# Three joined changes in a hybrid decoder step: stacked heads in the gated recurrence and turned own-block products of the sparse compression

**Profile.** The page is one execution under the profiler, slowest core; times in us unless marked ns, Lnnn a source line. Parts: engine busy times, 40 slices in busy tenths (PEclk is TensorE's granted clock), DMA queues, the critical chain, the costliest instruction groups (busy, mean ns, idle before and its releaser), DMA issues. The chain is left out here.

```text
span 2909.5 us, 45308 instructions
## 1 busy us (share of the span) xinstructions
PE 2451.6 (84%) x17958; PEld 2191.1 (75%) x17958; DVE 1513.4 (52%) x2533; ACT 1063.3 (37%) x1922; POOL 37.1 (1%) x24
## 2 busy tenths in 40 slices
PE   6998678999693776869998954889998997688998
PEld 6886546999681676349997944589998885548998
DVE  3352655654655642776545454476454343636645
ACT  3221434543343221035434422065344212525533
POOL 0000000000000000000000031000000000000000
PEclk9799788999896887579999977599999797889999
DMA  6521554555231001025553500345545442374552
GB/s 230 197 79 62 203 184 162 163 164 159 83 121 45 6 2 34 15 77 160 166 162 115 167 0 1 123 142 164 163 131 187 137 140 76 128 261 140 163 165 89
DMA packets 108978, 361.07 MB, mean 124 GB/s; under 512 B 12772, under 2 KB 13668, under 8 KB 105188
## 3 DMA queue, kind: packets, MB, share of 16 engines
q1 hardware_dynamic: 106468, 354.02, 37.5%
q10 hardware_dynamic: 2304, 4.20, 0.4%
HBM read 346.20 MB, written 28.61 MB: 129 GB/s over the span
## 5 line engine op out<-in xcount | busy, mean ns | idle before, releaser
L301 PE MATMUL bank<-uh,parts 128*128 128x288 f32 x1856 | 554.4, 299 | 30.2 <-DVE ul L355 30.2
L593 DVE TENSOR_TENSOR parts<-ring,parts 128x1024 fp32r<-128x1024 f32 x328 | 401.2, 1225 | 337.8 <-ACT parts L523 337.8
L302 PE MATMUL bank<-ul,parts 128*128 128x288 f32 x1856 | 550.4, 297 | 0.0
L303 PE MATMUL bank<-uh,parts 128*128 128x288 f32 x1856 | 548.4, 295 | 0.0
L523 ACT ACTIVATE parts<-ring 128x1024 fp32r<-128x1024 f32 x328 | 345.7, 1058 | 492.6 <-issue 241.8
L301 PE MATMUL bank<-hidden_high,parts 128*128 128x288 f32 x1280 | 382.7, 299 | 34.3 <-DVE hidden_low L647 34.3
L302 PE MATMUL bank<-hidden_low,parts 128*128 128x288 f32 x1280 | 380.7, 297 | 0.0
L303 PE MATMUL bank<-hidden_high,parts 128*128 128x288 f32 x1280 | 379.3, 296 | 0.0
L301 PEld LDWEIGHTS bank<-uh,parts 128*128 128x128 f32 x1856 | 350.7, 189 | 31.9 <-DVE ul L355 31.5
L303 PEld LDWEIGHTS bank<-uh,parts 128*128 128x128 f32 x1856 | 352.3, 190 | 0.0
L302 PEld LDWEIGHTS bank<-ul,parts 128*128 128x128 f32 x1856 | 351.3, 189 | 0.4
(11 more groups left out here) (489 smaller groups left out, 3734.0 us busy)
## 6 DMA issues: line engine op xcount, KB each, us to landing
ring<-in_wts SPq DMA_DIRECT2D x428, 512.0 KB, 3.5
xp<-in_cmp SPq DMA_DIRECT2D x112, 256.0 KB, 3.0
raw<-in_slc SPq DMA_DIRECT2D x64, 256.0 KB, 4.0
shared<-in_slc SPq DMA_DIRECT2D x64, 256.0 KB, 3.8
out_win_out<-in_win SPq DMA_DIRECT2D x16, 1016.0 KB
raw<-in_winT SPq DMA_DIRECT2D x8, 1024.0 KB, 7.6
shared<-in_winT SPq DMA_DIRECT2D x8, 1024.0 KB, 7.9
w<-in_w SPq DMA_DIRECT2D x2, 2048.0 KB, 8.1
```

Of the source, the lines that this page charges most:

```text
L301: pe.matmul(out, wh, src_h(k), start=(start and k == 0), stop=False)
L302: pe.matmul(out, wh, src_l(k), start=False, stop=False)
L303: mm = pe.matmul(out, wl, src_h(k), start=False, stop=(stop and k == 7))
L593: dve.tensor_tensor(parts[:, n % NHIGH, 1, :], ring(ch, first + n), parts[:, n % NHIGH, 0, :].bitcast(F32), ALU.subtract).then_inc(s["spli ...
```

**Timings so far.**

| what | us |
|---|---|
| median of 3 runs | 2911.34 (2908.99 to 2914.06) |
| profiled execution | 2911.28 (span 2909.5) |
| TensorE matmul busy | 2451.6 (84%) |
| TensorE weight load busy | 2191.1 (75%) |
| VectorE busy | 1513.4 (52%) |
| ScalarE busy | 1063.3 (37%) |
| GpSimd busy | 37.1 (1%) |
| mean granted clock of TensorE | 0.871 of full speed |

**Computes.**

```python
def nsa_compress(cmp_rows, pe, w1, w2, g_kc):
    B, T = cmp_rows.shape[:2]
    nc = T // CMP_BLOCK
    blk = cmp_rows[:, :nc * CMP_BLOCK].reshape(B, nc, CMP_BLOCK, 2, NSA_KV_HEADS, NSA_HEAD_DIM)
    blk = blk + jnp.transpose(pe, (1, 0, 2))[None, None, :, :, None, :]
    flat = jnp.transpose(blk, (0, 1, 3, 4, 2, 5)).reshape(B, nc, 2, NSA_KV_HEADS, CMP_BLOCK * NSA_HEAD_DIM)
    hid = jax.nn.gelu(jnp.einsum('bnekf,efm->bnekm', flat, w1))
    out = jnp.einsum('bnekm,emd->bnekd', hid, w2)
    return rmsnorm(out[:, :, 0], g_kc), out[:, :, 1]
```

```python
def hgrn2_scan(S0, q, k, v, log_f):
    B, T, H, DK = q.shape
    DV = v.shape[-1]
    c = math.gcd(T, HGRN_CHUNK)
    n = T // c
    chunks = lambda t: jnp.transpose(t.reshape(B, n, c, H, t.shape[-1]), (1, 0, 3, 2, 4))
    tri = jnp.tril(jnp.ones((c, c), dtype=bool))[:, :, None]

    def step(S, inp):
        qc, kc, vc, gc = inp
        b = jnp.cumsum(gc, axis=2)
        o = jnp.einsum('bhtd,bhdv->bhtv', qc * jnp.exp(b), S)
        rel = b[:, :, :, None, :] - b[:, :, None, :, :]
        dec = jnp.where(tri, jnp.exp(jnp.where(tri, rel, 0.0)), 0.0)
        att = jnp.einsum('bhtd,bhtsd,bhsd->bhts', qc, dec, kc)
        o = o + jnp.einsum('bhts,bhsv->bhtv', att, vc)
        bl = b[:, :, -1:]
        S = jnp.exp(bl[:, :, 0])[..., None] * S + jnp.einsum('bhsd,bhsv->bhdv', kc * jnp.exp(bl - b), vc)
        return S, o

    S, o = lax.scan(step, S0, (chunks(q), chunks(k), chunks(v), chunks(log_f)))
    return S, jnp.transpose(o, (1, 0, 3, 2, 4)).reshape(B, T, H, DV)
```

**Patch.** In HGRN2 the sample tokens of four heads are stacked on the 128 partitions. The read-out becomes, for each head, two products with the head's 32 query tokens as the stationary operand and the state moving, 512 columns each; the four heads of a group write four partition ranges of the same bank. VectorE keeps each sequence's own part with a mask and sums it, and a product with the identity turns the result. The updates read four partition ranges in the same way. ScalarE decays the odd heads and GpSimd the even ones, all eight states are loaded in earlier phases, and the wait for the stores moves to the next phase. In the compression, the gathered rows of the prompt become the stationary operand and the weights move, 256 columns each, with keys and values in two partition ranges; four transposes turn the result back. The gathering moves to the end of the projection phase, and the rest of the hidden weights is loaded before the pages. The sample attention of the sparse layers is the same text in both kernels: the diff holds no edit of it.

```diff
+        att4 = sb("att4", [P, 2, P])
+        S0 = sb("S0", [P, 4, DB * P])
+        flat = lambda x: x[:, :, :].rearrange("p h t -> p (h t)")
+        state = lambda h: S0[:, h, :] if h < 4 else flat((k, b)[h // 2 - 2])[:, (h % 2) * DB * P:(h % 2 + 1) * DB * P]
+        four = lambda x, g: x[:, 4 * g:4 * g + 4, SEQ:N]
+        ks, vs, KDs = (sb(x, [P, HG, NS]) for x in ("ks", "vs", "KDs"))
+        side = lambda x, g: x[:, 4 * g:4 * g + 4, :].rearrange("p h t -> p (h t)")
...
+            @s["block"].sync
+            def _(sp):
+                for h in range(4):
+                    sp.dma_start(state(h), dram["hgrn_s0"][0, :, h, :]).then_inc(ch.states_loaded[0], 16)
...
-                        for h in range(HG):
-                            mm = pe.matmul(ch.bank[4][0:NS, h * NS:(h + 1) * NS], kk[:, h, SEQ:N], qq[:, h, SEQ:N],
-                                           start=True, stop=True)
+                        for g4 in range(2):
+                            mm = pe.matmul(ch.bank[4][:, g4 * P:(g4 + 1) * P], side(KDs if r else ks, g4), four(qq, g4), start=True, stop=True)
...
+        vm = [flat(t)[:, 0:DB * P] for t in (t1, t2)]
...
+                for g4 in range(2):
+                    step(dve.tensor_tensor(vm[g4].rearrange("p (b v) -> p b v", b=DB), tok4[:, 2 + g4, :].unsqueeze(1).broadcast_to((P, DB, P)),
+                                           ch.c("batch").unsqueeze(2).broadcast_to((P, DB, P)), ALU.mult))
...
+        spread = [flat(KD)[:, g4 * DB * P:(g4 + 1) * DB * P] for g4 in range(2)]
+        gathered = flat(KD)[:, 2 * DB * P:].rearrange("p (g d) -> p g d", g=2)
+        own = [slice(NS * j, NS * j + NS) for j in range(4)]
+        sets = [(g4, f) for g4 in range(2) for f in range(2)]
+        with Phase(nc, "wide_done gathered o_done o_copied u_done scaled_even scaled_odd added dve") as s:
             @s["block"].sync
             def _(sp):
-                for j in range(4):
-                    sp.dma_start(S0[:, j, :], dram["hgrn_s0"][0, :, j, :]).then_inc(loaded[j], 16)
-                sp.dma_start(dram["hgrn_p"], S1[:, :]).then_inc(s["prompt_stored"], 16)
+                sp.dma_start(dram["hgrn_p"], S1[:, :]).then_inc(ch.states_stored, 16)
                 for h in range(HG):
-                    sp.wait_ge(s["added"], 2 * (h + 1))
-                    sp.dma_start(dram["hgrn_s"][h // 4, :, h % 4, :], S0[:, h % 4, :]).then_inc(s["stored"], 16)
-                    if h < 4:
-                        sp.wait_ge(s["stored"], 16 * (h + 1))
-                        sp.dma_start(S0[:, h, :], dram["hgrn_s0"][1, :, h, :]).then_inc(loaded[h], 16)
-                sp.wait_ge(s["prompt_stored"], 16)
-                sp.wait_ge(s["stored"], 16 * HG)
+                    sp.wait_ge(s["added"], 8 * (h // 4) + 4 + h % 4 + 1)
+                    sp.dma_start(dram["hgrn_s"][h // 4, :, h % 4, :], state(h)).then_inc(ch.states_stored, 16)
+
+            @s["block"].tensor
+            def _(pe):
+                def update(n):
+                    g4, f = sets[n]
+                    for j in range(4):
+                        if n >= 2:
+                            pe.wait_ge(s["added"], 4 * (n - 2) + j + 1)
+                        pe.matmul(ch.bank[4 * ((n + 1) % 2) + j][:, :], tok4[own[j], g4, :], vm[g4][own[j], f * 512:(f + 1) * 512],
+                                  start=True, stop=True).then_inc(s["u_done"], 1)
+
+                for g4 in range(2):
+                    pe.wait_ge(ch.states_loaded[g4], 16 * 4)
+                    for f in range(2):
+                        for j in range(4):
+                            mm = pe.matmul(ch.bank[2 * g4 + f][own[j], :], QD[:, 4 * g4 + j, SEQ:N], state(4 * g4 + j)[:, f * 512:(f + 1) * 512],
+                                           start=True, stop=True)
+                    mm.then_inc(s["wide_done"], 1)
+                update(0)
+                pe.wait_ge(s["gathered"], 2)
+                for g4 in range(2):
+                    out = ch.bank[0][:, g4 * P:(g4 + 1) * P]
+                    pe.matmul(out, tok4[:, 2 + g4, :], att4[:, g4, :], start=True, stop=False)
+                    mm = pe.matmul(out, gathered[:, g4, :], ch.c("ident"), start=False, stop=True)
+                mm.then_inc(s["o_done"], 1)
+                pe.wait_ge(s["o_copied"], 1)
+                for n in range(1, len(sets)):
+                    update(n)
+
+            @s["block"].scalar
+            def _(act):
+                def scale(h):
+                    act.wait_ge(s["wide_done"], h // 4 + 1)
+                    for b_ in range(DB):
+                        part = state(h)[:, b_ * P:(b_ + 1) * P]
+                        ins = act.activation(part, part, ACT.Copy, scale=ebl[:, h, 2 + b_:3 + b_])
+                    ins.then_inc(s["scaled_odd"], 1)
+
+                scale(1)
+                act.wait_ge(s["o_done"], 1)
+                act.activation(o[:, :, SEQ:N], ch.bank[0][:, 0:HG * NS].rearrange("p (h t) -> p h t", h=HG), ACT.Copy).then_inc(s["o_copied"], 1)
+                for h in range(3, HG, 2):
+                    scale(h)
+                act.wait_ge(s["o_copied"], 1)
+
+            @s["block"].gpsimd
+            def _(pool):
+                for h in range(0, HG, 2):
+                    pool.wait_ge(s["wide_done"], h // 4 + 1)
+                    st = state(h).rearrange("p (b v) -> p b v", b=DB)
+                    pool.tensor_tensor(st, st, ebl[:, h, 2:].unsqueeze(2).broadcast_to((P, DB, P)), ALU.mult).then_inc(s["scaled_even"], 1)
 
             @s["block"].vector
             def _(dve):
                 step = Steps(dve, s["dve"])
-
-                def mask(h):
-
-                    if h >= 2:
-                        dve.wait_ge(s["u_done"], h - 1)
-                    dve.tensor_tensor(vm[h % 2].rearrange("p (b v) -> p b v", b=DB),
-                                      vtok[0:NS, 2, h * P:(h + 1) * P].unsqueeze(1).broadcast_to((NS, DB, P)),
-                                      ch.c("batch", NS).unsqueeze(2).broadcast_to((NS, DB, P)), ALU.mult).then_inc(s["masked"], 1)
-
-                mask(0)
-                for h in range(HG):
-                    if h + 1 < HG:
-                        mask(h + 1)
-                    dve.wait_ge(loaded[h % 4], 16 * (h // 4 + 1))
-                    dve.wait_ge(s["o_done"], h + 1)
-                    st = S0[:, h % 4, :].rearrange("p (b v) -> p b v", b=DB)
-                    step(dve.tensor_tensor(st, st, ebl[:, h, 2:].unsqueeze(2).broadcast_to((P, DB, P)), ALU.mult))
-                    dve.wait_ge(s["u_done"], h + 1)
+                for g4 in range(2):
+                    dve.wait_ge(s["wide_done"], g4 + 1)
                     for f in range(2):
-                        part = S0[:, h % 4, f * 512:(f + 1) * 512]
-                        step(dve.tensor_tensor(part, part, ch.bank[2 * (h % 2) + f][:, :], ALU.add), s["added"])
-
-            @s["block"].tensor
-            def _(pe):
-                for h in range(HG):
-                    pe.wait_ge(loaded[h % 4], 16 * (h // 4 + 1))
-                    out = ch.bank[4][:, h * NS:(h + 1) * NS]
-                    cols = slice(h * P, (h + 1) * P)
-                    pe.matmul(out, vtok[0:NS, 2, cols], atts[:, h * NS:(h + 1) * NS], start=True, stop=False, skip_group_check=True)
-                    for b_ in range(DB):
-                        mm = pe.matmul(ch.bank[4][:, h * NS + DT * b_:h * NS + DT * (b_ + 1)],
-                                       S0[:, h % 4, b_ * P:(b_ + 1) * P], QD[:, h, SEQ + DT * b_:SEQ + DT * (b_ + 1)],
-                                       start=False, stop=(b_ == DB - 1), skip_group_check=True)
-                    mm.then_inc(s["o_done"], 1)
-                    pe.wait_ge(s["masked"], h + 1)
-                    if h >= 2:
-                        pe.wait_ge(s["added"], 2 * (h - 1))
-                    for f in range(2):
-                        mm = pe.matmul(ch.bank[2 * (h % 2) + f][:, :], ktok[0:NS, 2, cols], vm[h % 2][:, f * 512:(f + 1) * 512],
-                                       start=True, stop=True)
-                    mm.then_inc(s["u_done"], 1)
-
-            @s["block"].scalar
-            def _(act):
-                act.wait_ge(s["o_done"], HG)
-                act.activation(o[:, :, SEQ:N], ch.bank[4][:, 0:HG * NS].rearrange("p (h t) -> p h t", h=HG), ACT.Copy).then_inc(s["o_copied"], 1)
-                act.wait_ge(s["o_copied"], 1)
+                        ins = dve.tensor_tensor(spread[g4][:, f * 512:(f + 1) * 512].rearrange("p (b v) -> p b v", b=4),
+                                                ch.bank[2 * g4 + f][:, :].rearrange("p (b v) -> p b v", b=4),
+                                                ch.c("batch")[:, 4 * f:4 * f + 4].unsqueeze(2).broadcast_to((P, 4, P)), ALU.mult)
+                    step(ins)
+                    step(dve.tensor_reduce(gathered[:, g4, :].unsqueeze(2), spread[g4].rearrange("p (b v) -> p v b", b=DB), AX.X, ALU.add), s["gathered"])
```

(98 more changed lines are left out.)

79 lines of the change are left out of this document (37 added, 42 removed).

**Effect.** New time over old: 0.9746, so faster.

| kernel | median us | lowest to highest | runs |
|---|---|---|---|
| before | 2910.29 | 2908.99 to 2914.06 | 4 |
| changed | 2835.38 | 2833.64 to 2840.24 | 4 |

The ratio is 0.9746, with a 95% interval from 0.9733 to 0.9758: 74.9 us faster. In the profiled executions the span went from 2909.5 to 2832.3 us, 77.2 us less. The same instructions found in both traces show where. When layer 2's recurrence begins, the changed kernel is 19.0 us ahead, nearly all from layer 0's compression (1.3 us were there before that began). In the recurrence it gains 45.2 us more (64.2 us ahead behind its last phase), and the last 13.0 us come in layer 3.

What follows compares the result with a forecast made beforehand. TensorE was taken to set the pace in both changed places, with the pages then limiting the compression. From 2911 us, 40 for the compression and 33 for the recurrence were subtracted: 2838 us, range 2806 to 2866.

Steps and rivals of the forecast that it cites:

- its two causes: TensorE sets the pace in the compression, 40 us gained over two layers, and in HGRN2's last phase, 33 us gained.
- the price of the wide form: HGRN2's last phase: 16 wide read-outs and 16 updates of 512 columns, serially at 1.89 us each, take 60 us.
- partial overlap: HGRN2's last phase: the four partition ranges overlap in part, giving a phase of about 38 us, 33 us gained.
- GpSimd's decay: HGRN2's last phase: unpriced, it could hold the additions up.
- the way to a slower end: Ranges do not overlap, GpSimd's decay delays additions, pages eat the compression's gain: 2925 us; chance of slower 0.02.
- The 20 us a layer: Compression: gain counted for each layer once the pages become the limit, 40 us in all.
- 43 us of own products: Compression before: each layer's 64 own-block products take two passes, 128 weight loads of 0.333 us.
- 6 us of gathering: Compression before: TensorE idles about 6 us a layer ahead of the own products for VectorE's gathering.
- 30 us for the pages: Compression after: first chunk of 4 MB with 1.2 MB of weights needs about 30 us at 170 GB/s.

**Why the prediction was right, and which terms were not.**

Forecast were 2838 us, between 2806 and 2866; measured were 2835.4 us. The direction and its two causes hold, but that the sum is so near is luck: two errors of about 10 us cancelled in it. The recurrence gave 45 us where 33 were forecast, the compression 32 us where 40 were.

**Main cause.** Stacking the heads took the last phase of the recurrence from 72.2 to 28.1 us, 44 of the 77 us by which the span fell. The phase was bound by TensorE at half clock (busy 60.2 of 65.8 us), and the change removed that work: over the whole phase TensorE was busy 61.6 us before and 16.3 us after. With only the read-out put back to 64 products of 4 columns, the kernel took 2856.5 us, 21.1 us more, and the phase 48.8 us. The read-out is thus the largest single piece, about 21 us of the phase. Of the other 23.5 us (72.2 down to 48.8), some 5 us are the wait for the states at its start (5.0 us before, 1.0 us after) and the one at its end (5.5 us before the first eviction of the next phase, 4.2 us after); about 18 us are left for the updates and what went with them, which no longer go head by head through TensorE and VectorE. This rest is a subtraction and was not isolated; TensorE's updates alone took 30 us before (eight times 3.78) and 8.7 us with the read-out put back.

**The term that was off in the recurrence** was the price of the wide form. The forecast held that the same columns, one after the other, would take 60 us again, at 1.89 us for a product of 512 columns, unless partition ranges overlapped or the clock rose; it counted on partial overlap and gave the clock no term of its own. With all heads forced onto one partition range, read-outs and updates took 37 us (15.3 us from 1797.94 to 1813.3 us for the read-outs, then 3.7 and 17.9 us for the updates), and the kernel 2848.6 us, 13.2 us more than the changed one. The price of 1.89 us was one at half clock, read among narrow products. The granted clock was 1.00 in the second half of the wide serial read-outs and 0.50 throughout the old phase, although TensorE was busy in both. So most of the gain did not need the overlap that the forecast counted on: without it 29 of the phase's 44 us remain, and the overlap brought some 13 to 15 us, from runs that spread over 11 us.

**Overlap of partition ranges** was forecast as partial, and is nearly complete for the read-outs: 16 passes of 512 columns took 1.90 us on four ranges and 7.0 us on one, a factor of 3.7. The Trainium skill's "TensorEngine Tiling (Array Packing)", section Tiling Modes, says that different tiles can load weights and multiply in parallel, up to four for a 32-wide side; this trace agrees.

**GpSimd's decay**, named as the way to a slower end since no row priced it, costs 1.9 us a head and ran beside the other engines; four heads took 7.5 us in all. The longest stop of VectorE's additions, 2.99 us, was for ScalarE's share, as a line of VectorE's timeline in the changed kernel shows:

```profile
1814.58 3.08 DVE L1107 TENSOR_TENSOR S<-S,bank 128x512 f32<-128x512 f32 x5 [2.99 <-ACT S L1073]
```

**The compression** went the way that was described: the narrow products and about 6 us of waiting for the gathering left the path, and TensorE then waits 7.3 us for the pages. The first page product came 20.4 us earlier in layer 0 (1.3 of them were there before the stage) and 18.1 us in layer 3 (82.3 us ahead in all there, 64.2 of them from before), where 20 were forecast. With the products turned back and the gathering left early, the kernel took 2853.0 us, 17.6 us more: the turning is worth somewhat over half of the compression's gain; the rest, by subtraction, is the moved gathering and load order.

**Three terms were off there**, two of which cancelled. The 20 us a layer were 43 us of own products and 6 us of gathering, less 30 us for the pages.

First, the 43 us counted 128 weight loads at their median of 0.333 us one after the other. The trace before shows that they overlap: 139 loads lie in the 32.1 us from the first own product to the first page product, and 32 own passes took 6.88 us, 0.215 us each. So the old stage was 11 us shorter than forecast, with some 5 us of other products in it.

Second, the 30 us for pages and weights at 170 GB/s were 12 us too long: the stretch moved 326 to 373 GB/s, and the pages were there 17.75 us behind the first own product. The 170 GB/s were a mean over 53 us, and nearly all of those bytes moved in the 32 us of the old own products, at 280 GB/s. Nor do the bytes ahead of the pages set that moment by themselves: with 1.2 MB of weights loaded a phase earlier it came only 1.2 and 0.9 us earlier. Whether the issue of the requests sets it, or the DMA engines, full of both chunks' pages by then, stays open.

Third, 20 us a layer was a gain at the first page product, and it was taken for the gain at the end. At the end 19.0 us were left in layer 0 and 13.0 us in layer 3. A part is seen: the first 24 passes behind the wait began at clock 0.50 and took 7.7 us up to the next product. In the old kernel they began at half clock too but came up sooner, 6.9 us in layer 0 and 6.6 in layer 3, so this cost 0.8 and 1.1 us. In layer 3 the lead was still 79.5 us at the end of the page products and 77.2 us at the end of the program; where the rest went was not traced.

**The wait itself has a second price.** With the own products forced onto one partition range, slower by themselves, the kernel took 2827.5 us, 7.9 us less than the changed kernel. The page products started at the same distance, but TensorE idled 2.2 us instead of 7.3 and kept full clock, 5.45 us for the first 24 passes instead of 7.79. The Trainium skill's "TensorE: Matmul & The Clock Gate", section HAM oscillation, describes a wait for DMA behind which the next matmuls start at the low clock; the changed kernel's rows agree (0.50 in the first 4.3 us behind the wait). But 2.3 us a layer explain about 5 of the 7.9 us. And a kernel that filled the same wait by making each own product twice took 2826 to 2828 us in two runs and 2840 to 2841 us in two; in its trace the clock held behind 1.94 us of idle time in layer 0 and fell behind 2.20 us in layer 3 (7.13 us for the 24 passes). So it is not settled that the clock behind the wait is the cause of the whole difference.

**What to carry to other kernels.**

A price per product read in a stretch at half clock is not the product's price: look at the granted clock of that stretch, and ask whether the change also removes what stood between the products. Nor is the length of one record its price, where records overlap: 139 weight loads of 0.333 us lay in 32 us. In both stages here, products of few columns against a full weight load were worth turning or stacking even where nothing overlapped; partition ranges that ran side by side came on top in the recurrence, and gained nothing in the compression, where the pages were awaited. And a gain ahead of a wait is counted at the end of the wait, with the clock that the wait leaves behind.

**What was not expected of the hardware.**

- Narrow products did not hold the clock although TensorE was never idle: with the own products turned back, 24 passes of 33 columns took 3.13 us and the next 32, behind two passes of another kind, 6.88 us, 0.13 and 0.22 us each, the latter at clock 0.50. Serial passes of 512 columns did the reverse: 16 in 8.60 us, the next 16 in 7.0 us at clock 1.00. Serial updates over 32 tokens, also 512 columns wide, fell again: the clock was 0.59 in the stretch with 24 of them in 17.91 us, read from the line below (the kernel with one partition range; the clock stands third from the right).

```profile
core 0: us, PE busy (x) PEld busy (x) DVE busy (x) ACT busy (x) POOL busy (x), PEclk, DMA share, GB/s
1818.50:1836.60 18.10, 17.91 (x24) 6.73 (x24) 8.07 (x13) 7.05 (x25) 0.00 (x0) 0.59 0.45 177
```

- Making TensorE slower ahead of a wait made the kernel faster: with the own products forced onto one partition range it took 2827.5 us against 2835.4 us, four runs each, whose ranges do not meet.
- Runs of one kernel, that with the own products made twice, lay in two pairs 14 us apart (2826.3 and 2827.7, 2840.0 and 2841.2 us), and its profiled execution lost 6.6 us against the changed kernel's between the two compressions, in parts that the edit does not touch. Differences of a few us are therefore not explained here.
